# First products of the projection and feed-forward stages taken tile by tile, and a later wait in the down products

## What was changed

A new `pe_tile` holds the three matmuls of a tile. `pe_chunk` can wait for each input tile before its products. `pe_two` takes the first two chunks of a projection side by side, the second three tiles behind the first, each tile as it is made. The up loops of the feed-forward stages take their first chunk of every pass with a wait for each tile; the down stages wait at the start for the last pass but one of the up loop, and for the last pass only ahead of the third part.

```diff
@@ -259,17 +259,37 @@
     def chunk_ready(self, eng, s, i, j, layer=0):
         self.m.held(eng.wait_ge(*self.m.count(self.chunk_done, s.number(i, j, layer) + (PRIME + 1))))
 
-    def pe_chunk(self, pe, s, i, j, bank, hi, lo, layer=0, first=True, last=True):
-
+    def pe_tile(self, pe, s, j, k, bank, hi, lo, first, last):
+        wh, wl = self.whi[(s.first + j) % RAW], self.wlo[(s.first + j) % LO]
+        b = slice(k * P, k * P + P)
+        pe.matmul(bank[:, :], wh[:, b], hi[:, k, :], start=first, stop=False)
+        pe.matmul(bank[:, :], wh[:, b], lo[:, k, :], start=False, stop=False)
+        return pe.matmul(bank[:, :], wl[:, b], hi[:, k, :], start=False, stop=last)
+
+    def pe_chunk(self, pe, s, i, j, bank, hi, lo, layer=0, first=True, last=True, tiles=None):
 
         kt = s.chunks[j][3]
-        wh, wl = self.whi[(s.first + j) % RAW], self.wlo[(s.first + j) % LO]
         self.m.held(pe.wait_ge(*self.m.count(self.lo_made, s.number(i, j, layer) + (PRIME + 1))))
         for k in range(kt):
-            b = slice(k * P, k * P + P)
-            pe.matmul(bank[:, :], wh[:, b], hi[:, k, :], start=first and k == 0, stop=False)
-            pe.matmul(bank[:, :], wh[:, b], lo[:, k, :], start=False, stop=False)
-            ins = pe.matmul(bank[:, :], wl[:, b], hi[:, k, :], start=False, stop=last and k == kt - 1)
+            if tiles is not None:
+                self.m.held(pe.wait_ge(*self.m.done(tiles(k))))
+            ins = self.pe_tile(pe, s, j, k, bank, hi, lo, first and k == 0, last and k == kt - 1)
+        ins.then_inc(self.chunk_done, 1)
+
+    def pe_two(self, pe, s, banks, hi, lo, layer, tiles, lag=3):
+
+        for k in range(KD + lag):
+            if k < KD:
+                if k == 0:
+                    self.m.held(pe.wait_ge(*self.m.count(self.lo_made, s.number(0, 0, layer) + (PRIME + 1))))
+                self.m.held(pe.wait_ge(*self.m.done(tiles(k))))
+                ins = self.pe_tile(pe, s, 0, k, banks[0], hi, lo, k == 0, k == KD - 1)
+                if k == KD - 1:
+                    ins.then_inc(self.chunk_done, 1)
+            if k >= lag:
+                if k == lag:
+                    self.m.held(pe.wait_ge(*self.m.count(self.lo_made, s.number(0, 1, layer) + (PRIME + 1))))
+                ins = self.pe_tile(pe, s, 1, k - lag, banks[1], hi, lo, k == lag, k == KD + lag - 1)
         ins.then_inc(self.chunk_done, 1)
 
 
@@ -517,7 +537,8 @@
 
 
 
-    def __init__(self, mc, stream, hi, lo, ready, put, order=lambda j, x: x, scale=lambda j: 1.0, blocks=False):
+    def __init__(self, mc, stream, hi, lo, ready, put, order=lambda j, x: x, scale=lambda j: 1.0, blocks=False, tiles=None):
+        self.tiles = tiles
         self.mc, self.s, self.hi, self.lo, self.ready, self.put = mc, stream, hi, lo, ready, put
         self.order, self.scale, self.blocks = order, scale, blocks
 
@@ -529,7 +550,9 @@
             m.held(pe.wait_ge(*m.done(f"{s.name}.out{j - 4 if j >= 4 else self.last(j)}", back=0 if j >= 4 else 1)))
             self.mc.pe_chunk(pe, s, i, j, self.mc.bank[j % 4], self.hi, self.lo, layer)
         if s.passes == 1:
-            for j in range(s.body):
+            if self.tiles is not None:
+                self.mc.pe_two(pe, s, self.mc.bank, self.hi, self.lo, layer, self.tiles)
+            for j in range(2 if self.tiles is not None else 0, s.body):
                 if j >= 4:
                     m.held(pe.wait_ge(*m.done(f"{s.name}.out{j - 4}")))
                 self.mc.pe_chunk(pe, s, 0, j, self.mc.bank[j % 4], self.hi, self.lo, layer)
@@ -635,8 +658,8 @@
 
     def pe(self, pe, layer):
         s, m = self.s, self.mc.m
-        self.mc.need(pe, *self.ready)
-        for j in range(s.body):
+        self.mc.pe_two(pe, s, self.mc.bank, self.hi, self.lo, layer, self.ready)
+        for j in range(2, s.body):
             if j >= 4:
                 m.held(pe.wait_ge(*m.done(f"{s.name}.out{j - 4}")))
             self.mc.pe_chunk(pe, s, 0, j, self.mc.bank[j % 4], self.hi, self.lo, layer)
@@ -783,18 +806,19 @@
 
     def pe(self, pe):
         mc, m, nm = self.mc, self.mc.m, self.nm
-        m.held(pe.wait_ge(*m.done(self.ready)))
+        tiles = lambda k: f"{self.ready}{k}"
         def up(i, j):
 
             m.held(pe.wait_ge(*m.done(f"{nm}.{'mul' if j % 2 else 'silu'}{j // 2}", back=1)))
-            mc.pe_chunk(pe, self.up, i, j, mc.bank[j], mc.hh, mc.hl)
+            mc.pe_chunk(pe, self.up, i, j, mc.bank[j], mc.hh, mc.hl, tiles=None if j else tiles)
         mc.run(pe, self.up, up)
-        m.held(pe.wait_ge(*m.done(f"{nm}.alo0")))
-        m.held(pe.wait_ge(*m.done(f"{nm}.alo1")))
+        m.held(pe.wait_ge(*m.done(f"{nm}.alo1", back=1)))
         def down(i, j):
             o, part = divmod(j, 3)
             if part == 0:
                 m.held(pe.wait_ge(*m.done(f"{nm}.f{o}", back=1)))
+            if part == 2:
+                m.held(pe.wait_ge(*m.done(f"{nm}.alo1")))
             mc.pe_chunk(pe, self.down, i, j, mc.bank[o], mc.ah[:, part * 8:, :], mc.al[:, part * 8:, :],
                         first=part == 0, last=part == 2)
         mc.run(pe, self.down, down)
@@ -860,17 +884,18 @@
 
     def pe(self, pe, layer):
         mc, m, nm = self.mc, self.mc.m, self.nm
-        m.held(pe.wait_ge(*m.done(self.ready)))
+        tiles = lambda k: f"{self.ready}{k}"
         def up(i, j):
             m.held(pe.wait_ge(*m.done(f"{nm}.tap0{j}", back=1)))
-            mc.pe_chunk(pe, self.up, i, j, mc.bank[j], mc.hh, mc.hl, layer)
+            mc.pe_chunk(pe, self.up, i, j, mc.bank[j], mc.hh, mc.hl, layer, tiles=None if j else tiles)
         mc.run(pe, self.up, up)
-        m.held(pe.wait_ge(*m.done(f"{nm}.alo0")))
-        m.held(pe.wait_ge(*m.done(f"{nm}.alo1")))
+        m.held(pe.wait_ge(*m.done(f"{nm}.alo1", back=1)))
         def down(i, j):
             o, part = divmod(j, 3)
             if part == 0:
                 m.held(pe.wait_ge(*m.done(f"{nm}.f{o}", back=1)))
+            if part == 2:
+                m.held(pe.wait_ge(*m.done(f"{nm}.alo1")))
             mc.pe_chunk(pe, self.down, i, j, mc.bank[o], mc.ah[:, part * 8:, :], mc.al[:, part * 8:, :],
                         layer, first=part == 0, last=part == 2)
         mc.run(pe, self.down, down)
@@ -995,9 +1020,9 @@
         self.s_c = S_("l.pc", self.s_a.end, 1, [("l_tm", 6, j, KD) for j in range(6)])
         self.s_o = S_("l.wo", self.s_c.end, 2, [("l_wo", 4, j, KD) for j in range(4)])
         pj, v3 = self.pj, self.v3
-        self.p_a = LayerProject(mc, self.s_a, ["l1.h7"], self)
+        self.p_a = LayerProject(mc, self.s_a, lambda k: f"l1.h{k}", self)
         self.p_c = LayerTokens(mc, self.s_c, self.p_a.done(), self)
-        self.ff = ConvFeedForward(mc, "l.ff", self.s_o.end, "l2.h7", per, self.col,
+        self.ff = ConvFeedForward(mc, "l.ff", self.s_o.end, "l2.h", per, self.col,
                                   lambda k: self.mod[:, bass.ds(k + 40, 1)])
         assert self.ff.end - first == per
     def col(self, name, k=0):
@@ -1959,19 +1984,19 @@
         up = passes * 4
         ada = [Modulation(mc, n, f, ready, ins["ada"]) for n, f, ready in (
             ("ada1.", 0, "n1.h7"), ("ada2.", up, "ada1.3"), ("ada3.", up + 8, "n3.h7"))]
-        ff1 = FeedForward(mc, "ff1", 0, "n1.h7", (ada[0], ada[1]))
+        ff1 = FeedForward(mc, "ff1", 0, "n1.h", (ada[0], ada[1]))
         a_kq = Stream("a.kq", ff1.end, 1, [("w_akq", 8, j, KD) for j in range(8)])
         a_v = Stream("a.v", a_kq.end, 1, [("w_av", 4, j, KD) for j in range(4)])
         b_kq = Stream("b.kq", a_v.end, 1, [("w_bkq", 12, j, KD) for j in range(12)])
         b_v = Stream("b.v", b_kq.end, 1, [("w_bv", 6, j, KD) for j in range(6)])
         gates = Stream("gate", b_v.end, KD, [("w_ga", 1, 0, KD), ("w_gb", 1, 0, KD), ("w_ba", 1, 0, 4), ("w_bb", 1, 0, 6)])
         w_out = Stream("wo", gates.end, 2, [("w_out", 4, j, KD) for j in range(4)])
-        ff2 = FeedForward(mc, "ff2", w_out.end, "n3.h7", (ada[2], None))
+        ff2 = FeedForward(mc, "ff2", w_out.end, "n3.h", (ada[2], None))
         turn_by = lambda j: "dve" if j % 2 else "act"
         whole = slice(0, T)
-        pa_kq = Project(mc, a_kq, mc.hh, mc.hl, ["n2.h7"],
+        pa_kq = Project(mc, a_kq, mc.hh, mc.hl, [],
                         lambda i, j: ((qa if j // 4 else ka)[:, j % 4, :], turn_by(j)),
-                        scale=lambda j: HD ** -0.5 if j // 4 else 1.0)
+                        scale=lambda j: HD ** -0.5 if j // 4 else 1.0, tiles=lambda k: f"n2.h{k}")
         pa_v = ProjectTokens(mc, a_v, mc.hh, mc.hl, pa_kq.done(), va, [(4, 0, 4, 512, 0, by_time)])
         near = []
         for p in range(4):
```

## The program it belongs to

```python
def _swiglu(x, w_gate, w_up, w_down):
    return (jax.nn.silu(x @ w_gate) * (x @ w_up)) @ w_down

# first block
f = _swiglu(_rmsnorm(x, ffn1_pre_g[l]), ffn1_w_gate[l], ffn1_w_up[l], ffn1_w_down[l])
x = x + 0.5 * _rmsnorm(f, ffn1_post_g[l])
h = _rmsnorm(x, mix_pre_g[l])
proj = h @ w_in[l]
...
f = _swiglu(_rmsnorm(x, ffn2_pre_g[l]), ffn2_w_gate[l], ffn2_w_up[l], ffn2_w_down[l])
x = x + 0.5 * _rmsnorm(f, ffn2_post_g[l])

# second block, for each of two layers
h = _rms_norm(x, norm1_g[l]) * (1.0 + sc1) + sh1
pa, pb, pc, pd = _split(h @ w_in[l], GROUP_COLS)
...
x = x + g1 * (y @ w_out[l])
h = _rms_norm(x, norm2_g[l]) * (1.0 + sc2) + sh2
x = x + g2 * _conv_glu_ffn(h, ffn_up[l], ffn_conv[l], ffn_conv_b[l], ffn_down[l])
```

## Where the time went without the edit

| what | value |
|---|---|
| time, median of three runs | 3063.34 us (3060.89 to 3074.0) |
| time of the profiled execution | 3059.79 us |
| span of the profile | 3058.0 us |
| tensor engine (PE) busy | 2699.4 us, 88% |
| vector engine (DVE) busy | 1029.4 us, 34% |
| scalar engine (ACT) busy | 1122.9 us, 37% |
| GpSimd engine (POOL) busy | 1145.1 us, 37% |
| chain that ended last | PE 80%, DVE 7%, ACT 5%, issue 5%, POOL 2% |
| lines L270 to L272 (`pe_chunk`) in that chain | 61% |
| mean granted clock of the tensor engine | 0.92 |

### Profiler output for the unedited kernel

How to read it: one execution, slowest core, us unless ns; L and a number is a source line. 1 busy time by engine, 2 the same in 40 slices (tenths; PEclk the granted TensorE clock), 3 DMA queues, 4 the chain that set the end, 5 groups by cost and what they waited for, 6 DMA issues and landing times.

```text
span 3058.0 us, 51312 instructions
## 1 busy us (share of the span) xinstructions
PE 2699.4 (88%) x16480; PEld 2137.0 (70%) x16480; DVE 1029.4 (34%) x1776; ACT 1122.9 (37%) x1605; POOL 1145.1 (37%) x580
## 2 busy tenths in 40 slices
PE   6999969988996999949997869999889977699988
PEld 4887857776875887837695458777666854588777
DVE  3333132222215443032735234330128453233310
ACT  4443133334424443234424325552234243255521
POOL 2444424544442444413323324443333233244433
PEclk9999979999997999979996679999889975799999
DMA  5565313211323564322200013222322000133222
GB/s 175 183 205 168 122 48 111 91 50 59 93 88 108 181 205 140 95 74 76 76 4 2 28 56 96 90 89 85 113 63 76 17 2 15 55 91 94 90 82 83
DMA packets 78125, 273.45 MB, mean 89 GB/s; under 512 B 8592, under 2 KB 9360, under 8 KB 77840
## 3 DMA queue, kind: packets, MB, share of 16 engines
q1 hardware_dynamic: 77968, 271.40, 28.1%
HBM read 269.27 MB, written 2.10 MB: 89 GB/s over the span
## 4 chain that ended last, share of the span: by engine, by line
PE 80%; DVE 7%; ACT 5%; issue 5%; POOL 2%; ACTq 1%; DMA 0%; DVEq 0%; POOLq 0%; SPq 0%
PE bank L270 21%; PE bank L272 20%; PE bank L271 20%; PE bank L1625 4%; PE bank L1372 4%; POOL w_lo L255 2%; DVE tmp L325 1%; DVE h_lo L331 1%; PE bank L1649 1%; DVE tmp L906 1%; ACT tmp L283 1%; PE bank L292 1%; PE bank L686 1%; PE bank L688 1%; PE bank L687 1%
## 5 line engine op out<-in xcount | busy, mean ns | idle before, releaser
L255 POOL TENSOR_TENSOR w_lo<-raw,w_hi 128x1024 fp32r<-128x1024 f32 (+2 forms) x406 | 946.1, 2332 | 1563.2 <-PE bank L272 1199.8
L270 PE MATMUL bank<-h_hi,w_hi 128*128 128x512 f32 x2112 | 836.8, 396 | 124.7 <-DVE h_lo L331 53.9
L271 PE MATMUL bank<-h_lo,w_hi 128*128 128x512 f32 x2112 | 829.9, 393 | 0.0
L272 PE MATMUL bank<-h_hi,w_lo 128*128 128x512 f32 x2112 | 829.5, 393 | 0.0
L246 ACT ACTIVATE w_hi<-raw 128x1024 fp32r<-128x1024 f32 x408 | 427.5, 1055 | 498.5 <-PE bank L272 450.7
L270 PEld LDWEIGHTS bank<-h_hi,w_hi 128*128 128x128 f32 x2112 | 402.0, 190 | 228.0 <-issue 132.8
L272 PEld LDWEIGHTS bank<-h_hi,w_lo 128*128 128x128 f32 x2112 | 401.2, 190 | 85.5
L271 PEld LDWEIGHTS bank<-h_lo,w_hi 128*128 128x128 f32 x2112 | 402.3, 190 | 83.2 <-issue 0.5
L270 PE MATMUL bank<-hidden_hi,w_hi 128*128 128x512 f32 x704 | 282.0, 401 | 23.1 <-DVE hidden_lo L913 15.6
L271 PE MATMUL bank<-hidden_lo,w_hi 128*128 128x512 f32 x704 | 281.0, 399 | 0.0
L272 PE MATMUL bank<-hidden_hi,w_lo 128*128 128x512 f32 x704 | 280.9, 399 | 0.0
(11 more groups left out here) (388 smaller groups left out, 3101.4 us busy)
## 6 DMA issues: line engine op xcount, KB each, us to landing
ada<-in_ada SPq DMA_DIRECT2D x96, 512.0 KB, 4.5
raw<-in_ff_up SPq DMA_DIRECT2D x88, 512.0 KB, 5.7
raw<-in_l.ff_up SPq DMA_DIRECT2D x88, 512.0 KB, 3.6
raw<-in_l_fm SPq DMA_DIRECT2D x36, 512.0 KB, 3.7
raw<-in_ff_down SPq DMA_DIRECT2D x32, 512.0 KB, 3.6
raw<-in_l.ff_down SPq DMA_DIRECT2D x32, 512.0 KB, 3.6
raw<-in_l_wo SPq DMA_DIRECT2D x16, 512.0 KB, 3.6
raw<-in_ff_down SPq DMA_DIRECT2D x16, 384.0 KB, 3.1
```

Of the source, the lines that this page charges most:

```text
L255: pool.tensor_tensor(self.wlo[lo][:, 0:kt * P], self.raw[slot][:, 0:kt * P], self.whi[slot][:, 0:kt * P].bitcast(F32), ALU.subtract).then_ ...
L270: pe.matmul(bank[:, :], wh[:, b], hi[:, k, :], start=first and k == 0, stop=False)
L271: pe.matmul(bank[:, :], wh[:, b], lo[:, k, :], start=False, stop=False)
L272: ins = pe.matmul(bank[:, :], wl[:, b], hi[:, k, :], start=False, stop=last and k == kt - 1)
```

## Timing with the edit

The kernel now needs 2.7% less time.

The changed kernel takes 2981.06 us (median of four runs, 2971.63 to 2993.48) against 3062.34 us before (median of four): 81 us less. The ratio is 0.9729, 95% interval 0.9685 to 0.9773, a gain of 70 to 96 us. The two profiled executions differ by 76.1 us in span.

What follows compares the result with a forecast made beforehand. The tensor engine, busy 88% of the span, was taken to set the end, its idle time being attacked. Gains of 22, 27 and 27 us, gross 76, less 13 us friction, gave 3000 us, range 2982 to 3028 us.

Steps and rivals of the forecast that it cites:

- the gains: Tensor engine idle time filled before seven projection or up stages and four down stages: 22, 27 and 27 us.
- the deduction: 13 us off for third-chunk waits on low halves, earlier weight splits in down stages, and repeated tile waits in feed-forward loops.
- a gross of 76 us: Sum before friction: 22 us at four feed-forward stages, 27 us at three two-chunk stages, 27 us at the down stages.
- The worst case: Each of 352 repeated tile waits breaks the product flow by 0.23 us: 81 us, ending near 3068 us; no own chance.
- Feed-forward starts: Four feed-forward stages, lone first chunk keeps up: one tile left instead of eight, about 5.5 us each, 22 us.
- Two chunks side by side: Three stages: five tile products remain after the last tile instead of sixteen, about 9 us each, 27 us.
- Down starts: Four down stages start on older hidden tiles; waits of 15.6 and 7.6 us vanish, with slow restarts: 27 us.
- the slow restart: Half-clock products just after idle time at the four down stages, claimed to vanish with the waits: 1 to 1.5 us each.

## Review

### Why the prediction had the gains right and the deduction wrong

The forecast was 3000 us, 2982 to 3028; the time is 2981.06 us, just under the range.

**The main cause of the outcome** is the idle time of the tensor engine in front of products, now filled. Its busy time stayed at 2699 us. In the traces the seven projection and up stages that now take their input tile by tile gained 51.0 us, and the four down stages that now wait later for the newest hidden tiles gained 24.9 us, together 75.9 of the 76.1 us between the spans. Each part was run alone: with the tile-by-tile starts alone the kernel took 3010.69 us, 52 us less than before; with the later down wait alone 3031.81 us, 31 us less.

**The step that failed** is the one that took 13 us off a gross of 76 us for friction: the third chunk of weights waiting for its low half where a stage takes its first two chunks side by side, the weight splits of the down stages, and the tile waits repeated in every pass. The runs show some 3 us in its place. In the three stages with two chunks side by side, the third chunk's first product came 0.05, 0.31 and 0.32 us later than the 0.23 us between products. The up stages of the second block took 0.8 us longer each. One of the first block took 0.9 us longer, because weights arrived late, not because of tile waits: in a run with eight tile waits in every chunk, 1056 more of them, that stage took its old 233.69 us, and the kernel 2983.67 us. In the changed kernel's trace 154 of the 176 waits that have an instruction of their own (51 ns) run while a product is still at work; the other 22 are the first of each pass. No down stage was seen to wait for its weight splits: the 2.65 us that the profile puts down to them in each layer fell to 0.22 us when another wait was moved. The worst case that the prediction gave, one product's time for each repeated wait and 81 us in all, never came near. Without the deduction the same sum gives 2986 us.

**What was luck.** The gain of 81 us exceeds the forecast 63 us (76 less 13) by 18 us. Some 10 of them are the deduction. Some 3 us are stretches that the change leaves alone and that happened to be shorter in the profile after, and 5 us the difference between the medians and the profiled executions. So the time fell below the range by 0.9 us with help from spread.

**Feed-forward starts: right in kind, two terms wrong in opposite ways.** 5.5 us each was forecast, 22 us in all, on the ground that one tile of eight is left when the last one lands. They brought 5.3, 5.9, 7.1 and 7.3 us, 25.6 us. Fewer products moved than forecast: 10 and 11 products of the first chunk were left in the first block and six in each layer, where one tile has three. The tiles' pace was read too slow: the last two of the second block come 1.0 us apart and not 2.1, those of the first block 1.4 and then 0.7 us apart, while a tile's three products take 1.3 us at the half clock; and the first product started 3.2 us (first block) and 6.2 or 6.4 us (second) after the first tile. The clock gave back more than forecast: before, 7 to 11 products ran at the half clock (granted clock 0.50) behind the last tile; after, none, because they ran while the tiles were made. In the trace before, products start 0.43 us apart at the half clock and 0.23 us apart at the full one. (The Trainium skill, "TensorE: Matmul & The Clock Gate", in its section "Wait — 56ns, not 53.3ns?", states 426.7 and 215.7 ns for 512 columns; the trace agrees on the first, with 427 ns, and with 227 ns is slightly above the second.)

**Two chunks side by side: right, a little large.** 27 us was forecast for three stages with 15 products left behind the last tile; 25.4 us came, with 22, 19 and 19 left. With one streamed chunk there instead, the 48 products ended 8.05 us later over the three stages, in part because the clock stayed at the half past the last tile.

**Down starts: right in kind, too large.** 27 us was forecast: 23.2 us of waits that vanish, and 1 to 1.5 us each for the slow restart. 24.9 us came. In the first block the waits vanished (first down product 0.23 us behind the last up one). In the second block 3.0 us were left of 8.2 us: a bank wait counted back by one pass fell, in the first pass, on a tap of the last up chunk. With its target moved earlier the first down product started after 0.6 us. (The Trainium skill's "Perfetto Trace Analysis", section "Identifying Dependency Chains", says that an instruction waiting on several engines may have semaphore instructions put before it; here it was such an instruction that showed the wait.) So 18.2 us of waiting went, and the restart gave the other 6.7 us: before, 7 to 11 products of each down stage ran at the half clock; after, six in layer 0 and none in the other three.

**Left open**: the medians differ by 81 us, the profiled executions by 76 us. The interval of 70 to 96 us holds both, and the runs do not tell whether the last 5 us are more than spread. The late first product of the first block's up stages stands in the trace under the high half of a later tile (`h_hi`); that this is again a wait counted back by one pass was not tested there.

### What to carry to other kernels

Where a stage waits for all of an input that is made tile by tile, what counted here is the work left when the last tile lands, and whether the clock is full by then, not how early the first product starts. Two outputs side by side leave fewer products behind and leave the engine fewer pauses; a stage that consumes old data first can start before the newest is done. Before taking a deduction for repeated waits, see whether the engine is still busy with earlier work when it reaches them; and look at what a wait counted back by one pass means in the first pass. When you forecast how many tiles are left, read the pace of the last tiles, not of the first.

### What the runs showed of the hardware

- Waits already met cost the tensor engine nothing that these traces show when they compare with a constant (233.69 us for an up stage with none and with 352 of them) and less than 0.01 us each with a register (240.3 against 241.6 us).
- Starting earlier can end later: up products that began 0.86 us after the first tile, with pauses, had 24 products at the half clock, four of them behind the last tile, and ended their first chunk 2.08 us after it; begun 6.2 or 6.4 us after the first tile, in one stretch, they had 14 and 12, none behind the last tile, and ended 1.56 and 1.49 us after it.
- A pause between products can leave the clock or drop it: of the 3.0 us between the last up product and the first down product, in the two layers of the changed kernel, one was followed by six products at the half clock and the other by none.
- The releaser that a profile infers for a wait need not be what held it. It named the weights' low half for 2.65 us; moving a bank wait left 0.22 us of them.
